# Mixture-of-experts stage: four experts in natural order instead of five, the fifth place for the first of the sorted order

**Profiler page.** The page is one execution under the profiler, slowest core; times in us unless marked ns, Lnnn a source line. Parts: engine busy times, 40 slices in busy tenths (PEclk is TensorE's granted clock), DMA queues, the critical chain, the costliest instruction groups (busy, mean ns, idle before and its releaser), DMA issues.

```text
span 1538.2 us, 25850 instructions
## 1 busy us (share of the span) xinstructions
PE 1389.9 (90%) x9319; PEld 919.0 (60%) x9319; DVE 718.5 (47%) x1486; ACT 434.3 (28%) x1017; POOL 406.0 (26%) x595
## 2 busy tenths in 40 slices
PE   4999998989999898999988599999999989999881
PEld 2877777678887545555544277776775455555440
DVE  3655555455755335652212425555556366422224
ACT  3334234243344211000000455555543110000002
POOL 3232021020223001334422333344420013443320
PEclk9799999999999998999999899999999999999996
DMA  8253653542114336999999613211118279999995
GB/s 349 103 197 133 219 192 138 193 148 106 49 56 170 94 128 242 400 417 419 420 419 419 272 35 118 83 69 68 68 69 303 80 265 407 419 418 419 419 396 192
DMA packets 56696, 350.34 MB, mean 228 GB/s; under 512 B 18408, under 2 KB 18880, under 8 KB 30992
## 3 DMA queue, kind: packets, MB, share of 16 engines
q1 hardware_dynamic: 44992, 332.02, 54.5%
q0 software_dynamic: 11520, 16.83, 3.0%
q10 hardware_dynamic: 80, 0.04, 0.0%
HBM read 342.45 MB, written 27.34 MB: 240 GB/s over the span
## 4 chain that ended last, share of the span: by engine, by line
PE 72%; DMA 15%; DVE 7%; ACT 3%; issue 2%; SPq 0%; ACTq 0%; POOL 0%; DVEq 0%; POOLq 0%
PE PS L1000 9%; PE PS L752 8%; DMA hT<-in_moe_w_down_dram 7%; PE PS L754 7%; PE PS L753 7%; PE PS L943 6%; PE PS L1007 5%; DMA Dr<-in_ada_w_dram 4%; PE PS L835 3%; PE PS L854 3%; PE PS L723 2%; PE PS L851 2%; PE PS L1027 2%; PE PS L1017 2%; PE PS L1176 2%
## 5 line engine op out<-in xcount | busy, mean ns | idle before, releaser
L752 PE MATMUL PS<-hHi,Whi 128*128 128x512 f32 x512 | 228.2, 446 | 4.6 <-issue 3.9
L1242 ACT COPY arena<-PS 128x512 f32<-128x512 f32 (+3 forms) x256 | 112.5, 458 | 334.1 <-PE PS L835 177.0
L754 PE MATMUL PS<-hHi,Wlo 128*128 128x512 f32 x512 | 203.5, 397 | 0.0
L753 PE MATMUL PS<-hLo,Whi 128*128 128x512 f32 x512 | 202.7, 396 | 0.0
L1000 PE MATMUL PS<-Wr,arena 128*64 128x256 f32 x1408 | 165.5, 389 | 9.8 <-DVE arena L2017 9.8
L2229 POOL TENSOR_TENSOR Wlo<-Wr,Whi 128x512 fp32r<-128x512 f32 (+1 forms) x80 | 104.9, 1329 | 189.3 <-ACT Whi L1242 188.4
L1000 PEld LDWEIGHTS PS<-Wr,arena 128*64 128x64 f32 x1408 | 101.6, 140 | 88.4 <-issue 28.5
L1448 ACT ACTIVATE arena<-PS 128x128 f32<-128x128 f32 x72 | 20.0, 278 | 466.2 <-PE PS L1000 380.3
L2284 POOL DMA_INDIRECT y_rows<-arena x72 | 77.0, 1070 | 260.3 <-DVE arena L2029 254.1
L752 PEld LDWEIGHTS PS<-hHi,Whi 128*128 128x128 f32 x512 | 98.0, 191 | 36.4 <-issue 22.4
L754 PEld LDWEIGHTS PS<-hHi,Wlo 128*128 128x128 f32 x512 | 97.6, 191 | 22.4
(11 more groups left out here) (362 smaller groups left out, 2416.3 us busy)
## 6 DMA issues: line engine op xcount, KB each, us to landing
Wr<-in_moe_w_gate_up_dram SPq DMA_DIRECT2D x52, 2048.0 KB
Dr<-in_ada_w_dram SPq DMA_DIRECT2D x42, 1024.0 KB, 26.7
Dr<-in_moe_w_down_dram SPq DMA_DIRECT2D x28, 1024.0 KB
arena<-in_moe_w_gate_up_dram SPq DMA_DIRECT2D x14, 2048.0 KB
hT<-in_moe_w_down_dram SPq DMA_DIRECT2D x26, 1024.0 KB
Wr<-in_gdn_w_dram SPq DMA_DIRECT2D x8, 2048.0 KB, 8.6
Wr<-in_fox_w_dram SPq DMA_DIRECT2D x8, 2048.0 KB, 7.7
shift_scale<-in_moe_w_down_dram SPq DMA_DIRECT2D x12, 1024.0 KB
```

The lines of the kernel that those rows point to most:

```text
L752: mm(out_ap, a_hi, b_hi, start=(k == 0), stop=False)
L753: mm(out_ap, a_hi, b_lo, start=False, stop=False)
L754: return mm(out_ap, a_lo, b_hi, start=False, stop=(k == KD - 1))
L1242: return nc.scalar.copy(dst, src)
```

**Old kernel.**

| what | value |
|---|---|
| time, median of 3 runs | 1548.01 us (1538.45 to 1548.21) |
| profiled execution: time, span | 1539.93 us, 1538.2 us |
| TensorE busy | 1389.9 us (90%) |
| VectorE busy | 718.5 us (47%) |
| ScalarE busy | 434.3 us (28%) |
| GpSimd busy | 406.0 us (26%) |
| chain that ended last | PE 72%, DMA 15%, DVE 7% |
| DMA over the span | 350.34 MB, mean 228 GB/s |

**Reference program.**

```python
for i in range(DEPTH):
    ...
    x = x + g1 * y
    h = rms_norm(x) * (1.0 + sc2) + sh2
    x = x + g2 * hier_moe(h, ...)

def hier_moe(h, w_group, b_group, w_router, b_router, w_gate_up, w_down):
    ...
    g_p, g_idx = lax.top_k(g_prob, 1)
    e_top, e_idx = lax.top_k(e_sel, TOP_K)
    e_w = jax.nn.softmax(e_top, axis=-1) * g_p
    ...
    for gi in range(N_GROUPS):
        hu = jnp.einsum('td,edf->tef', t, w_gate_up[gi])
        gate, up = jnp.split(hu, 2, axis=-1)
        act = jax.nn.silu(gate) * up * combine[:, gi, :, None]
        y = y + jnp.einsum('tef,efd->td', act, w_down[gi])
```

**Change tried.** The number of places filled in natural order goes from five to four, the seventh group gets its single expert too (so there are still 36 items and 33 places), and place 4 is loaded after the order is known, with no product to wait for. The slots are mapped to other buffers, so that the arena and the shift/scale and hT rows serve other places. The gather for item 4 moves behind the second slot table.

```diff
-FIRST = 5
+FIRST = 4
 SLOTS = 5
...
-        big, low, one = FIRST + b, FIRST + 2 * g - 1 + 2 * n, FIRST + g + n
+        big, low, one = FIRST + b, FIRST + 2 * g + 2 * n, FIRST + g + n
...
-        if n < g - 1:
-            rank_at.append(one)
-            base[one], cap[one] = C * len(items), C
-            items.append((at + 3,))
+        rank_at.append(one)
+        base[one], cap[one] = C * len(items), C
+        items.append((at + 3,))
...
-        down_w = [Dr[:, 0, :], Dr[:, 1, :], hT_rows[:, 0:2048], hT_rows[:, 2048:4096], shift_scale[:].rearrange("p s d -> p (s d)")]
-        up_rows = [arena[:, 0:KD * T] if u is None else Wr[:, u].rearrange("p k n -> p (k n)") for u in (3, 1, None, 0, 2)]
+        down_w = [Dr[:, 0, :], Dr[:, 1, :], shift_scale[:].rearrange("p s d -> p (s d)"), hT_rows[:, 0:2048], hT_rows[:, 2048:4096]]
+        up_rows = [arena[:, 0:KD * T] if u is None else Wr[:, u].rearrange("p k n -> p (k n)") for u in (1, 3, 2, 0, None)]
...
-                for e in (0, 4):
+                for e in (1, 2):
                     expert_load(layer, e, e)
...
-                        expert_load(i, 1, 1)
-                        expert_load(i, 2, 2)
+                        expert_load(i, 0, 0)
...
                 sp.wait_ge(r_ps, i + 1)
-                down_load(i, 4, 4)
                 for e in range(2, 4):
                     down_load(i, e, e)
...
                 sp.wait_ge(idx_ok, 4 * i + 2)
+                for p in range(FIRST, SLOTS):
+                    e = expert_at(p)
+                    expert_load(i, e, p)
+                    down_load(i, e, p)
                 for s in range(NI):
-                    for p in range(FIRST, NP):
+                    for p in range(SLOTS, NP):
...
-                    for p in range(FIRST, NP):
+                    for p in range(SLOTS, NP):
...
-                        sp.wait_ge(m["gu_ps"], max(ENDS[q] for q in ((28, 29), (30, 31))[p]) + 1)
+                        sp.wait_ge(m["gu_ps"], max(ENDS[q] for q in ((28,), (29, 30))[p]) + 1)
...
                 for e in range(4):
                     take(e, e)
-                take_again(0, 0)
                 put(0, 0, None)
                 pool.wait_ge(idx_ok, 4 * i + 3)
+                take_again(0, 0)
                 take_again(1, 1)
```

**Forecast.** Each expert stage was taken to end with its DMA-bound stream of loads, of unchanged length, so only its start could move. Terms: -2 - 1.5 - 2 + 2 = -3.5 us; forecast 1544.5 us, range 1535 to 1554.

**Outcome.** Run time went up by 1.2%.

The changed kernel takes 1561.70 us (median of 4 runs, 1557.79 to 1565.34) where the kernel before takes 1547.07 (4 runs, 1538.45 to 1548.21): 1.0117 times as long, 95% interval 1.0081 to 1.0154. It is slower, and outside the predicted range.

What follows compares the result with a forecast made beforehand.

Steps and rivals of the forecast that it cites:

- The stage ends when its stream of experts ends: End of each layer's expert stage: DMA engines set the pace, 418 GB/s from 763 to 853 us; the stream gets no shorter.
- The last group gets a single expert at the end: End of each expert stage: charged, together with the fifth item's waiting rows, 1 us for each layer.
- the fifth item's rows wait: Fifth item: its rows wait for the second slot table; shares the 1 us charge for each layer.
- the way to the other side: Place 9's load, released by item 5, finds DMA engines empty: some 5 us per layer, 1557 us; over 1% slower: chance 0.08.
- Its 7.5 us are not a gain: Fifth place's load from about 604 us: 3.15 MB at 418 GB/s only replaces a load that used to be done before.
- the earlier start: Stream start: first gather 2 us sooner in layer 0, 1 to 2 in layer 1; shorter gate-up pause, 1 us each layer.

**Why the prediction was wrong.**

The forecast was 1544.5 us, no change; 1561.7 came. The main cause is the new single expert at the end of the plan: with it alone moved back to the first group, the changed kernel took 1547.67 us beside a kernel before at 1542.12, and its two expert stages (from each output projection on) 12.8 us less than the changed kernel's, of a loss of 17.9. The second is a hole in the stream of weight loads, a stretch of some 25 us in each layer in which the DMA engines fall from 418 to as little as 250 GB/s and about 5 us of transfers are missed. The late gather of item 4's rows opens it.

- **"The stage ends when its stream of experts ends."** Half right, and the step that hid the main cause. In layer 0 the DMA engines were busy for the last 92 us here too (419 GB/s). But TensorE's work behind the last pair's weights is serial, and it grew: from the start of the pair's down product to the end of the last one it takes 4.5 us before and 13.1 and 13.4 in the two layers after. One more item stands behind the last pair, and since the gate-up of an item is issued ahead of the down product of the one before it, that adds a gate-up, an activation and a down product, and the pair's own product runs at a low clock. In layer 1 of the kernel before, the premise did not hold at all: its last down products waited for no weights, and the stage ended on 30.3 us of TensorE's work behind a load that landed at 1477.45.
- **"The last group gets a single expert at the end", and the fifth item's rows wait, charged 1 us for each layer together.** This term was mis-sized. With the single alone moved to the end in the kernel before, the last down product ended 6.1 us later in layer 0 and 6.8 in layer 1: the work from the pair's down product on was 8.9 and 8.2 us longer, and the pair began 2.9 and 1.4 us sooner, being one place earlier in the stream. The time of that kernel grew by 0.53% (0.26 to 0.81%). The waiting rows cost almost as much again: with item 4 made to work on rows that are known early, the changed kernel's stages shrank by 10.4 us.
- **The hole as the way to the other side (5 us in each layer, 1557 us).** The place, the sign and the size were right, and it was given too little weight. Place 9's load (the next into the fifth place's slot) went out at 654.95, with item 5's gate-up, and no longer at 639.96. Counting what was moved below 418 GB/s in the stretches of 5 us under 400 GB/s, over the 50 us in which items 2 to 8 run, 5.0 us of transfers are missing in layer 0 and 4.6 in layer 1, where 0.3 and 0.3 were missing before. The reason given, that item 5 and not item 4 releases the load, is only a part: with a one-item expert at place 4 the hole shrank to 2.6 and 2.1 us, and with the gather early it vanished though item 5 still released place 9. So the late gather, with its pause of TensorE of 4.85 us, is needed for the hole, and the release that spans two items makes it about twice as large; alone it opens none.
- **"Its 7.5 us are not a gain" and the earlier start.** The direction was right, the size was not: the forecast had 5.5 us of gain in all from the earlier starts, and 4.0 came. Counted from the output projection of layer 0, the fifth place's load goes out at 72.0 us and the next at 76.7, where that next one used to go at 83.3; the 6.6 us are not all gained, as the fifth place's 3.15 MB keep the engines busy for 7.5 us from 72.0 on. The stream begins 11.3 us sooner and is one load longer: 3.8 us sooner in effect. In layer 1 it is 7.7 us sooner and one load longer, 0.2. In layer 0 the gather's landing (3.1 us for 6.4) and the first gate-up (3.67 for 6.33) came better than forecast. With both the single moved back and item 4 on early rows, so that only the starts are left of the change, the stages were 3.8 us shorter than before.

The sum, then: -3.8 - 0.2 for the starts and +4.7 + 4.3 for the hole, by rows, and +12.8 for the tail, by the run with the single moved back, which makes 17.8; the stages show 17.9. It is rougher than it looks: in a second trace of the changed kernel 4.5 and 7.6 us were missing in the hole, and layer 1's stage was only 0.7 us longer.

On the low clock: behind the pause of 6.46 us the pair's down product took 3.68 us at a granted clock of 0.50, which is the level of 1.2 GHz, where 1.92 were enough behind a pause of 1.54 us, at 1.00, the level of 2.4 GHz. The gate-up after it took 4.38 us where 3.67 is usual, at 0.83 on average. The Trainium skill, in "TensorE: Matmul & The Clock Gate", section "What's actually happening", puts it so: "the default state is throttled, and activity releases the throttle." The trace agrees: behind the longer wait the same product takes 1.9 times as long.

What stays open: with the single alone moved to the end, the stages of the trace grew by 14.7 us and the time by 4.0 to 12.5, and no run says why they differ. The part ahead of the stages runs between 531 and 544 us for no reason that an edit gives.

**What to carry to other kernels.**

In a stage that ends on a stream of loads, look at what the compute engine still has to do in series after the last awaited load, and keep the smallest remainder there: here one item moved from the start of the plan to its end cost 6.1 and 6.8 us, with the same bytes to load. Look in each stage, too, whether the last load is waited for at all. A buffer freed early helps only as long as the products that release the next buffers are not made late by it: list, for each load, the item that releases it, before and after. And an indirect gather that moves behind a table which is ready only when the DMA engines are full pays for it (9.05 us from its issue to the first product on its rows here, 3.10 for one on nearly idle engines).

**What the runs showed of the hardware.**

A VectorE operation on 128x8 elements (L2103, after L2104) took 0.28 us in the kernel before and 7.86 us in the changed one. In both, GpSimd was in its eight subtractions for the next layer (about 9.8 us in all); in the changed kernel the operation ended within 0.1 us of them (timelines of VectorE and of GpSimd):

```profile
875.63 7.86 DVE L2104 TENSOR_SCALAR modc<-modc 128x8 f32<-128x8 f32 x1 [3.83 <-DMA y_rows<-arena]
```

```profile
873.66 9.80 POOL L2230 TENSOR_TENSOR Wlo<-Wr,Whi 128x512 fp32r<-128x512 f32 x8
```

It was held so in six of the eight traces (5.6 to 8.1 us) and not in the other two (0.28 and 0.18 us). In the changed kernel it kept VectorE from the combined rows from 880.58, when they released TensorE, to 883.53; still it is no part of the loss, as from the end of layer 0's last down product to L1137 it is 50.5 us before and 50.1 after.

The Trainium skill, in "SBUF — State Buffer", section "Who interferes with whom", says that VectorE in a two-port mode, which such an operation can enter, and GpSimd take a shared port pair as an exclusive lock, so that the later one waits for a whole instruction. The traces agree only in part. One of the eight subtractions takes some 1.2 us, and the operation was either held for 5.6 to 8.1 us, ending within 0.1 us of the last of the eight in all six traces, or not at all; no run here shows what decides between the two.

The part ahead of the expert stages, which no edit touched, took between 531.3 and 544.3 us over eight traces, a spread of 13 us that is nearly as large as the effect under study. The part between the two stages was steady: 282.8 us before (907.65 to 1190.49) and 282.8 after (920.95 to 1203.72).
